# Strassen's seven products in the up projection of a decoder layer's feed-forward, in two phases through memory

**Trace summary.** How to read it: one execution, slowest core, us unless ns; L and a number is a source line. 1 busy time by engine, 2 the same in 40 slices (tenths; PEclk the granted TensorE clock), 3 DMA queues, 4 the chain that set the end, 5 groups by cost and what they waited for, 6 DMA issues and landing times.

```text
span 2676.8 us, 50797 instructions
## 1 busy us (share of the span) xinstructions
PE 2595.2 (97%) x21056; PEld 2529.2 (94%) x21056; DVE 1171.6 (44%) x1929; ACT 676.6 (25%) x716; POOL 126.3 (5%) x311
## 2 busy tenths in 40 slices
PE   7999999999998999999999999999999999999996
PEld 7989888999998999999999999999999999999996
DVE  5433233345345225445453444444453444344454
ACT  4222122322333213222221212122222222122222
POOL 0100000000000110000000000000000000000003
PEclk9999999999999999999999999999999999999998
DMA  6757665654654973444443444335433544445332
GB/s 190 248 182 251 213 229 189 200 169 157 215 164 130 304 246 84 124 149 165 133 148 122 159 146 150 126 125 186 149 131 120 178 136 147 126 137 174 125 123 82
DMA packets 365756, 436.98 MB, mean 163 GB/s; under 512 B 15281, under 2 KB 327025, under 8 KB 357361
## 3 DMA queue, kind: packets, MB, share of 16 engines
q1 hardware_dynamic: 359120, 412.79, 47.0%
q0 software_dynamic: 6432, 21.21, 2.2%
HBM read 419.52 MB, written 148.40 MB: 212 GB/s over the span
## 4 chain that ended last, share of the span: by engine, by line
PE 95%; DVE 3%; issue 1%; ACT 0%; DMA 0%; POOL 0%; DVEq 0%; SPq 0%; ACTq 0%; POOLq 0%
PE bPA L464 7%; PE bPB L464 7%; PE bPA L465 7%; PE bPA L466 7%; PE bPB L466 7%; PE bPB L465 7%; PE bT L464 5%; PE bT L465 5%; PE bT L466 5%; PE bSA L464 3%; PE bSA L465 3%; PE bSA L466 3%; PE bZ L466 2%; PE bSB L465 2%; PE bO L464 2%; PE bO L465 2%
## 5 line engine op out<-in xcount | busy, mean ns | idle before, releaser
L1040 DVE TENSOR_TENSOR w_low<-w_raw,w_high 128x2048 fp32r<-128x2048 f32 x196 | 448.9, 2290 | 256.0 <-ACT w_high L811 245.3
L811 ACT ACTIVATE w_high<-w_raw 128x2048 fp32r<-128x2048 f32 x195 | 371.8, 1907 | 455.6 <-PE bPB L466 455.6
L464 PE MATMUL bPA<-x_high,w_high 128*128 128x272 f32 x1376 | 410.0, 298 | 22.1 <-DVE w_low L1040 10.7
L464 PE MATMUL bPB<-x_high,w_high 128*128 128x272 f32 x1376 | 399.2, 290 | 0.0
L465 PE MATMUL bPA<-x_low,w_high 128*128 128x272 f32 x1376 | 399.0, 290 | 0.0
L466 PE MATMUL bPA<-x_high,w_low 128*128 128x272 f32 x1376 | 399.0, 290 | 0.0
L465 PE MATMUL bPB<-x_low,w_high 128*128 128x272 f32 x1376 | 397.3, 289 | 0.0
L466 PE MATMUL bPB<-x_high,w_low 128*128 128x272 f32 x1376 | 396.5, 288 | 0.0
L464 PEld LDWEIGHTS bPA<-x_high,w_high 128*128 128x128 f32 x1376 | 262.6, 191 | 33.9 <-issue 23.2
L464 PEld LDWEIGHTS bPB<-x_high,w_high 128*128 128x128 f32 x1376 | 259.5, 189 | 9.0 <-issue 8.6
L465 PEld LDWEIGHTS bPA<-x_low,w_high 128*128 128x128 f32 x1376 | 262.5, 191 | 1.9 <-issue 1.9
(11 more groups left out here) (338 smaller groups left out, 5568.0 us busy)
## 6 DMA issues: line engine op xcount, KB each, us to landing
w_raw<-in_w_up SPq DMA_DIRECT2D x88, 1024.0 KB, 5.8
out_v_sample<-in_cache_swa_v SPq DMA_DIRECT2D x112, 584.0 KB, 6.6
out_k_sample<-in_cache_swa_k SPq DMA_DIRECT2D x112, 584.0 KB, 6.5
w_raw<-in_w_in SPq DMA_DIRECT2D x48, 1024.0 KB, 6.9
w_raw<-in_w_down SPq DMA_DIRECT2D x44, 1024.0 KB, 5.2
cache_set<-in_k_sets SPq DMA_DIRECT2D x16, 1792.0 KB, 9.3
cache_set<-in_v_sets SPq DMA_DIRECT2D x16, 1792.0 KB, 7.7
w_raw<-in_w_out SPq DMA_DIRECT2D x16, 1024.0 KB, 8.7
```

Source lines behind the costliest of these rows:

```text
L464: pe.matmul(out, w_h, x_h, start=first, stop=False)
L811: act.activation(WH[c % 2][:, :], RAW[c % 2][:, :], ACT.Copy).then_inc(hi_done, 1)
L1040: dve.tensor_tensor(WL[c % 2][:, :], RAW[c % 2][:, :], WH[c % 2][:, :].bitcast(F32), ALU.subtract).then_inc(lo_done, 1)
```

**Starting point.**

| | us |
|---|---|
| median of 3 runs | 2677.16 (2676.12 to 2677.24) |
| the profiled execution | 2678.37 |
| its span | 2676.8 |
| PE busy | 2595.2 (97%) |
| DVE busy | 1171.6 (44%) |
| ACT busy | 676.6 (25%) |
| POOL busy | 126.3 (5%) |
| output projection ends, feed-forward begins | about 1030 after the start |

**Computes.**

```python
def conv_ffn(x, conv_s0, w_up, w_conv, b_conv, w_down):
    t = x.shape[1]
    u = x @ w_up
    u_ext = jnp.concatenate([conv_s0.astype(u.dtype), u], axis=1)
    c = b_conv
    for j in range(CONV_W):
        c = c + w_conv[j] * u_ext[:, j:j + t]
    a, val = jnp.split(c, 2, axis=-1)
    y = (jax.nn.silu(a) * val) @ w_down
    return y, u_ext[:, t:]
...
    h = x + jnp.concatenate([o_a, o_b], axis=-1) @ w_out
    f, conv_new = conv_ffn(rms_norm(h, g_ffn_norm), conv_s0, w_up, w_conv, b_conv, w_down)
    return h + f, s_a, k_buf, v_buf, conv_new
```

**Patch.** The up projection of a gate and value pair becomes a 2 x 2 block product: tokens in two halves, model tiles in two halves of eight, and the two weight tiles. Seven products (`FORMS`) of sums of blocks replace eight. Token forms are made once (`differences`, then split into high and low by `form_high` and `form_low`, 7 forms of 8 tiles x 272). Weight forms are made for each pair: DVE adds blocks in place (`add`, four a pair), ACT rounds each form of 128 x 1024 (`weight_hi`), DVE subtracts (`weight_lo`), in a ring of four forms. A product is 8 tiles x 3 matmuls. Running sums stay in PSUM: products 0, 2, 4 and 6 go on in one bank (`ALPHA`), 1 and 3 in another (`GAMMA`), 5 in a third (`BETA`), two sets in turn; ACT copies the sum as it stands after products 0, 1, 2 and 4 to SBUF (`snap`: `sum_1`, `sum_5`, `sum_2`, `sum_7`), and DVE combines these into the four results (`evict`). POOL now multiplies three of the four parts by the inverse norm and copies the conv history in.

The feed-forward runs in two phases: all 44 pairs up, each activation tile stored to memory; then all of the down projection, from activations read back in groups of four, then eight tiles. The residual goes to memory as well and comes back for the second phase. The up loop has five rounds of eight pairs behind four pairs in straight code, the down loop two rounds. All remaining cache copies stand in the up loop, 3 or 4 a pair. The diff, cut to its core:

```diff
+    def form_blocks(h, e):
+        v = h[:, :].rearrange("p (k t) -> p k t", k=KT)
+        return [v[:, 0:HK, 0:HALF], v[:, 0:HK, HALF:T], e[1][:, :, :], e[2][:, :, :], e[0][:, :, :], v[:, HK:KT, 0:HALF], v[:, HK:KT, HALF:T]]
...
+    ALPHA, GAMMA, BETA = bank[0:2], bank[2:4], bank[4:6]
...
+    BLOCK_OF = [(0, 0), (0, 0), (0, 0), (1, 1), (0, 1), (1, 0), (0, 0)]
+    NEEDS = [0, 1, 3, 0, 2, 0, 4]
...
@@ sync @@
+        def load_pair(q, qc, it=None):
+            src = [w_cols(w_up, q * P + s * DFF) for s in range(2)]
+            if qc >= 2:
+                sp.wait_ge(wf_lo, at(FORMS * (qc - 1), it, FORMS * LOOPED))
...
+        with sp.Fori(0, (PAIRS - GT) // LOOPED) as it:
+            n = 0
+            for j in range(LOOPED):
+                if j % GT == 0:
+                    load_history(it * 2 + (1 + j // GT), 1 + j // GT, it)
+                load_pair(it * LOOPED + (GT + j), GT + j, it)
+                for _ in range(4 if j % 2 else 3):
+                    copy_cache(n // COPIES, it + 3, n % COPIES)
+                    n += 1
...
@@ tensor @@
-        def up(c, f, it=None):
-            for x in range(2):
-                n = f + x
-                if x == 0:
-                    pe.wait_ge(lo_done, at(c + 1, it, 24))
-                if n >= 8:
-                    pe.wait_ge(fhalf_read, at(n - 7, it, 96))
-                s = c % 2
-                for kt in range(KT):
-                    w = slice(kt * P, (kt + 1) * P)
...
-                    ins = mm3(bank[n % 8][:, 0:HALF], WH[s][:, w], WL[s][:, w], XH[:, kt, t], XL[:, kt, t], kt == 0, kt == KT - 1)
...
+        def product(i, qc, it=None):
+            n = FORMS * qc + i
+            into = [ALPHA, GAMMA, ALPHA, GAMMA, ALPHA, BETA, ALPHA][i][qc % 2]
+            pe.wait_ge(wf_lo, at(n + 1, it, FORMS * LOOPED))
+            if i == 0 and qc >= 2:
+                pe.wait_ge(evicted, at(4 * (qc - 1), it, 4 * LOOPED))
+            if i in (2, 3, 4, 6):
+                pe.wait_ge(snapped, at(4 * qc + {2: 1, 3: 2, 4: 3, 6: 4}[i], it, 4 * LOOPED))
+            for k in range(HK):
+                if it is None and qc == 0 and k % 4 == 0:
+                    pe.wait_ge(form_lo, 2 * i + k // 4 + 1)
+                w = slice(k * P, (k + 1) * P)
+                pe.matmul(into[:, 0:HALF], ring(WH, n)[:, w], HI[i][:, k, :], start=k == 0 and i in (0, 1, 5), stop=False, skip_group_check=True)
+                pe.matmul(into[:, 0:HALF], ring(WH, n)[:, w], LO[i][:, k, :], start=False, stop=False, skip_group_check=True)
+                ins = pe.matmul(into[:, 0:HALF], ring(WL, n)[:, w], HI[i][:, k, :], start=False, stop=k == HK - 1, skip_group_check=True)
+            ins.then_inc(product_done, 1)
+        def pair(qc, it=None):
+            for i in range(FORMS):
+                product(i, qc, it)
+        for i in range(FORMS):
+            product(i, 0)
+            if i == 2:
+                pe.wait_ge(acc_done, 1 + KT)
+                pe.wait_ge(half_read, 2 * (U_OUT + KT))
+                sums(ACC)
+        for q in range(1, GT):
+            pair(q)
+        with pe.Fori(0, (PAIRS - GT) // LOOPED) as it:
+            for j in range(LOOPED):
+                pair(GT + j, it)
...
@@ scalar @@
+        def weight_hi(i, qc, it=None):
+            n = FORMS * qc + i
             if i == 0:
+                act.wait_ge(up_in[qc % 2], at(32 * (qc // 2 + 1), it, 16 * LOOPED))
+            if NEEDS[i]:
+                act.wait_ge(added, at(4 * qc + NEEDS[i], it, 4 * LOOPED))
+            if n >= 4:
+                act.wait_ge(product_done, at(n - 3, it, FORMS * LOOPED))
             else:
+                act.wait_ge(half_done, 2 * (U_OUT + 15 + n // 2))
+            act.activation(ring(WH, n), weight_block(qc % 2, *BLOCK_OF[i]), ACT.Copy).then_inc(wf_hi, 1)
+        def snap(i, qc, it=None):
+            src, dst, n, old = [(ALPHA, S1, 1, 3), (GAMMA, S5, 2, 2), (ALPHA, S2, 3, 1), (ALPHA, S7, 5, 2)][i]
+            act.wait_ge(product_done, at(FORMS * qc + n, it, FORMS * LOOPED))
+            if qc:
+                act.wait_ge(evicted, at(4 * (qc - 1) + old, it, 4 * LOOPED))
+            act.activation(dst[:, :], src[qc % 2][:, 0:HALF], ACT.Copy).then_inc(snapped, 1)
...
+        def segment(q, qc, it=None):
+            back = (q - 1, qc - 1, it)
+            weight_hi(0, qc, it)
+            snap(3, qc - 1, it)
+            weight_hi(1, qc, it)
+            if it is None and qc == 1:
+                act.wait_ge(ms_done, 4)
+                act.activation(RN[:, :], RN[:, :], ACT.Sqrt).then_inc(sqrt_done, 1)
+                act.wait_ge(conv_in, 32)
+            weight_hi(2, qc, it)
+            weight_hi(3, qc, it)
+            affine(1, *back)
+            snap(0, qc, it)
+            weight_hi(4, qc, it)
+            affine(0, *back)
+            snap(1, qc, it)
+            weight_hi(5, qc, it)
+            snap(2, qc, it)
+            weight_hi(6, qc, it)
+            gate(qc - 1, it)
...
@@ vector @@
+        def weight_lo(i, qc, it=None):
+            n = FORMS * qc + i
+            dve.wait_ge(wf_hi, at(n + 1, it, FORMS * LOOPED))
+            dve.tensor_tensor(ring(WL, n), weight_block(qc % 2, *BLOCK_OF[i]), ring(WH, n).bitcast(F32), ALU.subtract).then_inc(wf_lo, 1)
+        def add(i, qc, it=None):
+            k, s, k2, s2, lows, adds = [(0, 0, 0, 1, 1, 0), (0, 1, 1, 1, 0, 1), (0, 0, 1, 1, 2, 0), (0, 0, 1, 0, 3, 0)][i]
+            b = qc % 2
+            if i == 0:
+                dve.wait_ge(up_in[b], at(32 * (qc // 2 + 1), it, 16 * LOOPED))
+            if lows:
+                dve.wait_ge(wf_lo, at(FORMS * qc + lows, it, FORMS * LOOPED))
+            if adds:
+                dve.wait_ge(added, at(4 * qc + adds, it, 4 * LOOPED))
+            dst = weight_block(b, k, s)
+            dve.tensor_tensor(dst, dst, weight_block(b, k2, s2), ALU.add).then_inc(added, 1)
...
+        def evict(i, qc, it=None):
+            def snapped_(n):
+                dve.wait_ge(snapped, at(4 * qc + n, it, 4 * LOOPED))
+            def product_(n):
+                dve.wait_ge(product_done, at(FORMS * qc + n, it, FORMS * LOOPED))
+            a, b, c = ALPHA[qc % 2], BETA[qc % 2], GAMMA[qc % 2]
+            early, rest = slice(2, 2 + HALF), slice(2 + HALF, 2 + SEQ)
+            cut = SEQ - HALF
+            if i == 0:
+                snapped_(3)
+                product_(4)
+                ins = dve.scalar_tensor_tensor(UV[:, early], c[:, 0:HALF], -1.0, S2[:, :], ALU.mult, ALU.subtract)
+            elif i == 1:
+                snapped_(4)
+                if it is not None or qc:
+                    dve.wait_ge(co_ready, at(2 * qc, it, 2 * LOOPED))
+                dve.scalar_tensor_tensor(UV[:, rest], S7[:, 0:cut], -1.0, S5[:, 0:cut], ALU.mult, ALU.subtract)
+                ins = dve.scalar_tensor_tensor(sample_rows(UV), samples(S7[:, cut:HALF]), -1.0, samples(S5[:, cut:HALF]), ALU.mult, ALU.subtract)
+            elif i == 2:
+                product_(6)
+                ins = dve.tensor_tensor(UA[:, early], b[:, 0:HALF], S1[:, :], ALU.add)
+            else:
+                product_(7)
+                dve.tensor_tensor(UA[:, rest], a[:, 0:cut], RN[:, HALF:SEQ], ALU.mult)
+                ins = dve.tensor_tensor(sample_rows(UA), samples(a[:, cut:HALF]), samples(RN[:, SEQ:T]), ALU.mult)
+            ins.then_inc(evicted, 1)
...
+        def segment(q, qc, it=None):
+            back = (q - 1, qc - 1, it)
+            weight_lo(0, qc, it)
+            add(0, qc, it)
+            if it is not None or qc >= 2:
+                multiply(qc - 2, it)
+            evict(0, qc - 1, it)
+            add(1, qc, it)
+            weight_lo(1, qc, it)
+            evict(1, qc - 1, it)
+            add(2, qc, it)
+            if it is None and qc == 1:
+                dve.wait_ge(sqrt_done, 2)
+                dve.reciprocal(RN[:, :], RN[:, :]).then_inc(rn_done, 1)
+                dve.wait_ge(rn_done, 2)
+            weight_lo(2, qc, it)
+            evict(2, qc - 1, it)
+            weight_lo(3, qc, it)
+            evict(3, qc - 1, it)
+            add(3, qc, it)
+            weight_lo(4, qc, it)
+            taps(1, *back)
+            weight_lo(5, qc, it)
+            taps(0, *back)
+            weight_lo(6, qc, it)
...
@@ gpsimd @@
+        def pair_rows(q, qc, it=None):
+            j, gc = qc % GT, qc // GT
+            if it is not None or qc:
+                pool.wait_ge(prod_done, at(2 * qc, it, 2 * LOOPED))
+                alone()
...
+                pool.dma_start(dst, PR[:, :]).then_inc(act_stored, 16)
...
+            if it is not None or qc:
+                pool.wait_ge(conv_done, at(2 * qc, it, 2 * LOOPED))
+                alone()
+            for s, U in ((1, UV), (0, UA)):
+                ins = pool.tensor_copy(U[:, 2 + SEQ:UW].rearrange("p (b x) -> p b x", x=6)[:, :, 0:2],
+                                       CI[gc % 2][:, s, j, :].rearrange("p (b x) -> p b x", x=2))
+            ins.then_inc(hist_done, 1)
```

(10 more changed lines are left out.)

646 lines of the change are left out of this document (413 added, 233 removed).

**Predicted.** PE bounds the kernel before, DVE the changed pairs at 21.5 us. Up projection 983 plus 539 for the rest makes 1522 us for 1623; the 101 gained gives 2577, median 2576 us, range 2550 to 2640.

**Effect.** Run time went down by 4.0%.

The changed kernel takes 2569.68 us (median of 4 runs, 2567.04 to 2571.45) for 2677.2 before: a ratio of 0.9598, 95% interval 0.9581 to 0.9615. The forecast was 2576, its range 2550 to 2640. The profiled execution took 2570.93 us, its span is 2569.4. So the sum was 6 us high in 107, but several of its terms were wrong by more than that, in both directions.

A forecast was written before the change was run, and what follows sets the result against it.

The forecast's parts named there:

- Matmuls, 132 us: Up projection: 44 pairs go from 192 to 168 matmuls, 1056 fewer, saving 132 us of PE.
- DVE's chain without POOL, 20.0: Each up-projection pair: DVE work of 18.2 us plus holes of 1.2 and 0.5, 20.0, under PE's 21.06.
- POOL's price, 1.5 us a pair: Each up-projection pair: POOL's reading of SBUF delays DVE by 1.5 us, making 21.5.
- the remaining 1.95 cost 0.8 each: Of POOL's 3.6 us a pair, 1.95 outside holes and PSUM reads cost DVE 0.8 per us.
- the likeliest case, DVE at 21.5: Up-projection pairs take 21.5 us, set by DVE; forecast class of 21.06 to 22.0 us, chance 0.60.
- the second rival: Up-projection pairs: POOL falls into DVE's holes, PE sets 21.06 us, 2557 us in all; no chance apart from the forecast's.
- The lock: Up-projection pairs, first rival: shared SBUF reading charges DVE all of POOL's 3.6 us, 22.9 a pair, 2636 us; chance 0.27.
- Back edges, 5 each: Up loop: four back edges cost 5 us each, PE's 6.7 being partly work that DVE catches up with.
- Pair 0, 31.4: Start of the up projection: the first pair's last product ends 31.4 us after the output projection's last matmul.
- Pair 1, 3 us over: Second up-projection pair: the reciprocal replaces the 1.2 us hole and two small instructions come on top, 3 us extra.
- Switch, edge and end of the second phase: Down projection: back edge 6.7 us, phase switch about 2, window's end 0.7.
- Loads: Up-projection pairs: 4.5 MB in 21.5 us, 209 GB/s, is covered; the rival with loads as bound, 2727 us, chance 0.06.

The follow-up runs named there:

- e5_eighth: Changed kernel with an eighth product of 24 matmuls a pair, into an unread bank, in the loop's 40 pairs: 2692.44 us.
- e7_wide: e3_straight with three more POOL products of 224 columns a pair, result unused, where DVE has no hole: 2550.64 us in one run.
- e11_late: e9_edge with the weight load under way at PE's back branch held until the round's first product is done: 2547.89 us.
- e8_best: e3_straight with last projection evictions ahead of tile 6's differences, and in the second pair the reciprocal later and bank copies ahead of affines: 2537.09 us.
- e3_straight: Changed kernel with the up loop's five rounds of eight pairs written out as 40 pairs of straight code: 2540.49 us.
- e1_two: Changed kernel with PE's second of three passes left out of all seven up-projection products: 2532.71 us in one run.
- e10_thin: Changed kernel with POOL's three wide inverse-norm products cut to one column each, PE's work whole: 2572.27 us.
- e9_edge: Changed kernel with each round's 28 cache copies moved away from the weight loads under way at the loop's back branch: 2566.79 us.
- e6_front: e3_straight with the 140 cache copies behind the first 20 of its 40 pairs, 7 a pair: 2543.72 us in one run.

**Why the prediction was right, and where it wasn't.**

- **Matmuls, 132 us: right.** PE sets the pace, a matmul is worth 0.126 us; e5_eighth puts back 960 of them and 123 us.
- **DVE's chain without POOL, 20.0: right**, 20.2 measured with POOL's small copies beside it, the 1.2 us hole among it (1.20 and 1.21 in the trace).
- **POOL's price, 1.5 us a pair: wrong, 0.52 for the three products.** The step that failed is "the remaining 1.95 cost 0.8 each". I took the one overlap in the trace, in which POOL came first, for the usual case. Where DVE's instructions follow each other without a gap, POOL is the one that waits, and its small copies then slip through at a handing over and cost DVE next to nothing. The places that I had counted as free (the hole, the reads of PSUM) were free. So the likeliest case, DVE at 21.5, isn't what happened: the pair followed the second rival, PE at 21.06, which I had put at the near end of it; and its time (2557) isn't what came, since start and edges cost 20 us more than either case gave them. The errors cancel to 6 us; the point was closer than its reasons.
- **The lock.** The Trainium skill, page "SBUF — State Buffer", section "Who interferes with whom", states an exclusive lock, in which the engine that issues first blocks the other. The trace now agrees both ways: POOL first (1.60 for 1.22 in e7_wide) and DVE first (a copy of 1.09 for 0.198). But the sum that I drew from it, 2636, charged all of POOL's reading to DVE.
- **Back edges, 5 each: too low, 7.4.** I took the edges of before as they stood, two holes of 1.6 to 2.6 us and a slower clock, and let DVE's catching up shorten them. But an edge is PE waiting for its code, and the changed kernel's loads and copies lie on it: 4.5 to 5.9 us in one hole. With them moved away e11_late has 1.3 to 1.8.
- **Pair 0, 31.4: 5.3 short.** 3.0 of it is DVE's: the last weight low of pair 0 ends 31.4 us after the projection's end, where the sum had 28.4. The differences of tile 6 stand ahead of the last evictions (1.8; in e8_best the same weight low ends at 29.6), and POOL's sum stretches a difference by 1.0, the very lock that the sum priced in the pairs and not here. The other 2.3 is PE, which begins that product late: behind its 6.1 us of idle time the granted clock is 0.50 from 1032.4 to 1042.4, and again from 1049.4 to 1052.6 behind a wait of 2.8 us for ACT's first bank copy; the sum had it at full speed. (In e3_straight it does not fall again, and pair 0 is 1.4 us shorter.) With a third of PE's work left out (e1_two) pair 0 ends 3.1 us earlier, and the same weight low again at 31.4.
- **Pair 1, 3 us over: 8.4.** The reciprocal's place was in the sum; that PE's bank copy hangs on it by way of POOL and an affine was named as a new wait ("each further microsecond on POOL would then come through") and not priced there. With the scaling thinned (e10_thin) pair 1 takes 26.4, so 3.1 of it is POOL's.
- **Switch, edge and end of the second phase: 9.4 us, measured 3.7.** The branch there takes 3.7 us, and PE idles for 1.7 of it.
- **Loads: right**, and with more room than I gave them: 200 to 212 GB/s for 209 worked out.

**What to carry to other kernels.**

Moving work from the bound engine to an idle one pays matmul for matmul as long as the other's chain, its holes counted, stays below; measure that chain by leaving out part of the bound engine's work, since 0.4 us a pair of slack doesn't show otherwise. A lock between two engines costs the one whose instruction arrives second, so one overlap in a trace says nothing on who will pay: count who stands without gaps. And a loop's back edge wants the DMA engines quiet, or no loop.

**What the runs showed of the hardware that was not expected.**

- PE's taken branch at the end of these loops took 3.3 to 4.2 us with the DMA engines at most 21% busy over it, 5.6 to 6.8 in e9_edge (49 to 59%) and 6.5 to 7.9 in the changed kernel (97% or more). It ended 1.3 to 1.6 us after the last 16 KB packet of the instruction queue had landed.
- DMA engines moved 323 GB/s for 100 us beside a full PE (e6_front) without slowing it.
- A POOL copy of 16 columns takes 0.2 us alone and 1.2 behind a DVE instruction with two SBUF inputs (1143.09 beside 1143.03).
- The granted clock fell to 0.50 behind the 4.5 to 5.9 us in which PE stood at the changed kernel's edges. Behind 1.3 to 1.8 us it stayed at 1.00 at the five edges of e11_late, but behind 1.84 us at the second phase's edge of e10_thin it fell to 0.50 for 3 us, and at the edges of before, with two holes close together, it fell too.
